# Sixteen gating-unit products spread over two projections instead of sitting in pairs in one of them

### What is the reference?

```python
def _chunked_sgu(u, v, w_spatial, b_spatial, norm_g):
    v = _rmsnorm(v, norm_g)
    vc = v.reshape(B, S // CHUNK, CHUNK, N_GROUPS_B, GROUP_DIM_B)
    w = jnp.where(mask[None], w_spatial, 0.0)
    z = jnp.einsum('gts,bcsgd->bctgd', w, vc) + b_spatial.T[:, :, None]
    return u * z.reshape(B, S, WIDTH_B)
...
    out_b = _chunked_sgu(jax.nn.gelu(u_b), jax.nn.gelu(v_b), ...)
    merged = (jax.nn.sigmoid(g_a) * (out_a @ w_proj_a[l])
              + jax.nn.sigmoid(g_b) * (out_b @ w_proj_b[l]))
    x = x + merged @ w_out[l]
```

### What was edited?

The sixteen `z` units are the same. The eight with the first four groups now stand one behind each of the last eight `ub` units; the eight with the other four groups stand one ahead of each of the first eight `pa` units. Banks 5 and 6, and the two buffers for the biased sum, alternate from one `z` to the next. The eight `vn` instructions stand behind the first eight `ub` units, one each. The waits are counted anew: a `z` of the first four groups waits for 8 `ub` outputs instead of 16, and `pb` for 12 or 16 finished `z` units instead of 8 or 16.

```diff
     d.add(0.1, lambda: o.add('sgu_rs'))
+    def z(i):
+
+        bank = 5 + i % 2
+        o.add('z', i % 8, i // 8, bank=bank, free=o.bank_open[bank], n=i)
+        o.opens(bank, 'zadd')
     for b in range(4):
         for cc in range(2):
             for n in range(2):
                 fm(d, 'ub', (2 * b + cc, n), ubb[b])
-            d.add(0, lambda t=2 * b + cc: o.add('sgu_vn', t))
-
-    def z(tt):
-        for gh in range(2):
-            o.add('z', tt, gh, bank=5 + gh, free=o.bank_open[5 + gh], n=2 * tt + gh)
-            o.opens(5 + gh, 'zadd')
+                if b < 2:
+                    d.add(0, lambda t=4 * b + 2 * cc + n: o.add('sgu_vn', t))
+                else:
+                    d.add(0.3, lambda i=4 * b + 2 * cc + n - 8: z(i))
...
-    zi = 0
+    zi = 8
     for s in seq:
...
                 elif kind == 'pb':
-                    q.wait_ge(H['z_out'], 8 * (p[2] + 1))
+                    q.wait_ge(H['z_out'], 12 + 4 * p[2])
...
                 elif kind == 'z':
                     tt, gh = p
                     q.wait_ge(H['z'], w.n + 1)
-                    q.wait_ge(H['ub'], 16)
+                    q.wait_ge(H['ub'], 8 * (gh + 1))
...
-                    e.tensor_tensor(out=ztmp[gh], in0=psb[w.bank], in1=bspb[:, gh * 512:(gh + 1) * 512],
+                    e.tensor_tensor(out=ztmp[w.n % 2], in0=psb[w.bank], in1=bspb[:, gh * 512:(gh + 1) * 512],
                                     op=ALU.add).then_inc(SEM['zadd'])
                     q.wait_ge(H['zadd'], w.n + 1)
                     uv = uT[:, gh * 4:gh * 4 + 4, tt * 128:(tt + 1) * 128]
-                    e.tensor_tensor(out=uv, in0=ztmp[gh].rearrange("p (g t) -> p g t", g=4), in1=uv,
+                    e.tensor_tensor(out=uv, in0=ztmp[w.n % 2].rearrange("p (g t) -> p g t", g=4), in1=uv,
                                     op=ALU.mult).then_inc(SEM['z_out'])
```

### Where does the old version spend its time?

The page is one execution under the profiler, slowest core; times in us unless marked ns, Lnnn a source line. Parts: engine busy times, 40 slices in busy tenths (PEclk is TensorE's granted clock), DMA queues, the critical chain, the costliest instruction groups (busy, mean ns, idle before and its releaser), DMA issues.

```text
span 2173.9 us, 34824 instructions; the slowest of 8 cores (2149.4 to 2173.9 us)
## 1 busy us (share of the span) xinstructions
PE 2057.4 (95%) x13510; PEld 1207.1 (56%) x13510; DVE 724.0 (33%) x1396; ACT 599.4 (28%) x1053; POOL 142.8 (7%) x273
## 2 busy tenths in 40 slices
PE   3999999699999989998999899999999999999999
PEld 2885444234444444754468744444588644444888
DVE  2431132478888874016542410110111101100111
ACT  3534553578777642240000410000000000000000
POOL 0000001000000000000000000000000000000000
PEclk8999999899999999999999999999999999999999
DMA  8561149453333345832997144444344444443564
GB/s 218 152 108 33 33 78 151 85 90 84 90 92 98 93 107 136 210 69 44 260 228 177 31 87 78 78 78 76 55 74 81 86 78 78 78 78 66 104 118 122
DMA packets 80528, 221.72 MB, mean 102 GB/s; under 512 B 15408, under 2 KB 18096, under 8 KB 78064
## 3 DMA queue, kind: packets, MB, share of 16 engines
q0 software_dynamic: 38736, 137.34, 37.4%
q1 hardware_dynamic: 41632, 82.16, 11.6%
HBM read 328.20 MB, written 29.88 MB: 165 GB/s over the span
## 4 chain that ended last, share of the span: by engine, by line
PE 72%; DVE 12%; issue 4%; DMA 4%; ACT 3%; SPq 3%; DVEq 0%; ACTq 0%; POOL 0%; POOLq 0%
PE ps L1113 55%; PE ps L1124 14%; DVE arena L1503 5%; SPq L1695 3%; ACT arena L1263 2%; DVE arena L1399 1%; PE ps L1172 1%; DVE arena L1539 1%; DMA arena<-w_in 1%; DVE arena L1506 1%; DMA arena<-escr 1%; ACT arena L1303 1%; DMA arena<-arena 1%; PE ps L1145 1%; DVE arena L1543 1%
## 5 line engine op out<-in xcount | busy, mean ns | idle before, releaser
L1113 PE MATMUL ps<-arena 128*128 128x512 bf16 (+2 forms) x8256 | 1569.1, 348 | 2.9 <-DVE arena L1443 2.0
L1113 PEld LDWEIGHTS ps<-arena 128*128 128x128 bf16 (+1 forms) x8256 | 798.9, 98 | 682.1 <-issue 33.2
L1124 PE MATMUL ps<-arena 128*128 128x256 bf16 x2816 | 307.7, 273 | 2.0 <-DVE arena L1623 2.0
L1124 PEld LDWEIGHTS ps<-arena 128*128 128x128 bf16 x2816 | 275.4, 98 | 34.8 <-issue 3.0
L1376 ACT ACTIVATE arena<-ps 128x512 f32<-128x512 f32 x88 | 52.5, 597 | 690.7 <-PE ps L1113 690.7
L1623 DVE TENSOR_TENSOR arena<-ps,arena 128x512 bf16<-128x512 f32 x88 | 60.8, 691 | 540.5 <-PE ps L1113 540.5
L1503 DVE TENSOR_SCALAR_CACHE_REDUCE arena<-arena 128x2048 bf16<-128x2048 f32 (+6 forms) x112 | 172.6, 1541 | 5.4 <-DVE arena L1506 0.3
L1303 ACT ACTIVATE arena<-ps,arena 128x512 bf16<-128x512 f32 (+1 forms) x266 | 156.6, 658 | 56.8 <-PE ps L1172 55.5
L1630 DVE TENSOR_TENSOR arena<-arena,ps 128x256 f32<-128x256 f32 x128 | 53.8, 421 | 255.3 <-PE ps L1124 255.3
L1263 ACT ACTIVATE arena<-arena 128x2048 bf16<-128x2048 f32 x24 | 45.7, 1905 | 246.8 <-DVE arena L1617 228.3
L1323 ACT ACTIVATE arena<-ps,arena 128x512 bf16<-128x512 f32 (+1 forms) x160 | 94.9, 657 | 42.3 <-PE ps L1203 42.1
(11 more groups left out here) (105 smaller groups left out, 834.0 us busy)
## 6 DMA issues: line engine op xcount, KB each, us to landing
arena<-w_in POOLq DMA_DIRECT2D x96, 512.0 KB, 8.5
arena<-w_gate POOLq DMA_DIRECT2D x44, 512.0 KB, 7.0
arena<-w_up POOLq DMA_DIRECT2D x44, 512.0 KB, 6.1
arena<-x_perm SPq DMA_DIRECT2D x16, 1024.0 KB, 6.3
gscr<-arena SPq DMA_DIRECT2D x64, 256.0 KB, 3.4
arena<-gscr SPq DMA_DIRECT2D x64, 256.0 KB, 7.6
arena<-w_down POOLq DMA_DIRECT2D x32, 512.0 KB, 8.0
arena<-x_perm SPq DMA_DIRECT2D x32, 256.0 KB, 14.6
```

Of the source, the lines that this page charges most:

```text
L1113: ins = e.matmul(out, lhs(c), rhs(c), start=(c == 0), stop=(c == u.mms - 1))
L1124: ins = e.matmul(psb[tt][:, 0:256], aT[:, f0 + c, tt * 128:(tt + 1) * 128], slot[:, c, 0:256], start=(f0 + c == 0), stop=(f0 + c == 21))
```

### What were the times without the change?

| | before |
|---|---|
| runs | 2167.12, 2376.49, 2510.53 us (median 2376.49) |
| profiled execution: time; span of the slowest core | 2175.43; 2173.9 us |
| spans of the 8 cores | 2149.4 to 2173.9 us |
| PE busy | 2057.4 us (95%) |
| DVE busy | 724.0 us (33%) |
| ACT busy | 599.4 us (28%) |
| mean granted TensorE clock, per core | 0.988 to 0.994 |

### What was predicted before the run?

TensorE was taken to bound the kernel, losing time only to product pairs waiting for VectorE: 7 x 0.88 = 6.2 us, so 2167 - 6 = 2161 us, likely between 2152 and 2173, with 0.94 for within 2%.

### Faster or slower?

About level: a run takes 0.39% less time than it did.

| | before | after |
|---|---|---|
| all runs: median (lowest to highest, number) | 2171.95 (2159.74 to 2510.53, 22) | 2159.49 (2152.30 to 2447.27, 22) |
| profiled execution: time; span of the slowest core | 2175.43; 2173.9 (core 7) | 2153.31; 2151.7 (core 2) |
| first gating value output to last merging add, each core | 173.7 to 173.8 | 165.3 |

All times are in us. The ratio of the times is 0.9961, with a 95% interval of 0.9944 to 0.9977: a small gain, clear of zero. Of 2167.12 us that is 8.5 us, between 5.0 and 12.1. Runs in which the clock of a die was held down (up to 2447 and 2510 us) are left out of the ratio.

The account below looks back on a forecast made before the run.

Parts of the forecast that it names:

- TensorE paces this part, and loses time only where products stand in pairs: Product stretch: TensorE is the bound and loses time only there, each pair of product units waiting for VectorE.
- the pair waits for the add that frees its bank: Before a pair's second product, TensorE sits idle for 1.01 us until a bias add frees the bank.
- The sum, 0.88 us per pair and 6.2 us in all: Pairs at projection units: 3.38 - 2.50 = 0.88 us waiting each; the first finds banks free, seven pay, 6.2 us.
- 1.89 + 0.61 = 2.50 us is what unit and pair need: TensorE at projections: unit's matmuls 1.89 us plus pair with free banks 0.61 us, against 3.38 us start to start.
- keeps up, narrowly: Projections after the change: VectorE's add, multiply and eviction, about 2.1 us, fit TensorE's product and unit, about 2.2 us.
- Nearly all 6 us reach the end, and transfers could take some back: Behind the stretch: PE is busy for all 38 us, so the gain carries through; DMA engines at 0.88 could reduce it.
- The way to slower: Isolated products each cost PE 1.49 us, 16 costing 24 us against about 11 for eight pairs; about 2180 us, no separate chance.

### Why was the prediction right, and which term was too small?

**TensorE paces this part, and loses time only where products stand in pairs: right.** The stretch from the first gating value output to the last merging add of the projections shrank from 173.8 to 165.3 us on every core, and TensorE's seven waits for a bias add, 7.1 us as the profile counts them, are gone.

**Main cause: VectorE's own time.** A pair of products and a projection unit give VectorE two adds, two multiplies and an eviction. It takes 3.39 us for them, idle for no more than the 0.1 us between an add and its multiply, while TensorE needs 2.18 us, so TensorE was held to VectorE's pace. The change gives eight of the sixteen add-and-multiply chains to the time of the value units, where VectorE had been busy for 8.5 of 50.1 us, and spaces the other eight so that VectorE needs 2.00 us to TensorE's 1.95. What shows it: with the pairs kept and only the multiply cut to a sixteenth, the stretch fell by 6.0 us, while a third bank for the pairs gave 1.2 us and left waits of 1.06 us every 3.39 us. In the kernel after, the first eight products put back in pairs, but behind the value units, made no difference (165.3 to 165.4 us); the other eight put back in pairs, at the projections, cost 4.0 us. The prediction said that the pair waits for the add that frees its bank; that is what the bracket names, but the add is late because VectorE is behind, not because banks are few. The Trainium skill, "Perfetto Trace Analysis", section "Matmuls", advises turning independent matmul groups through different banks so that evacuation overlaps; here the third bank was worth 1.2 of 8.5 us, because the engine that evacuates was full.

**The sum, 0.88 us per pair and 6.2 us in all: the mechanism was right, the size too small.** The step that was mis-sized is "1.89 + 0.61 = 2.50 us is what unit and pair need". Those are lengths of rows, and a row of several matmuls includes the whole recorded length of its last one, which the next unit overlaps: in the kernel after, a product that follows a unit's row of 1.89 us starts 1.73 us after it (984.84 - 983.11). What a thing costs TensorE is read from start to start. There, too, two projection units in a row end 1.73 us apart, as the VectorE instructions that wait for them show, and two value units without a product 3.45 us apart, as ScalarE's outputs show:

```profile
1006.94 0.69 DVE L1606 SCALAR_TENSOR_TENSOR arena<-arena,ps 128x512 f32<-128x512 f32 x1 [0.24 <-PE ps L1116]
...
1008.67 0.69 DVE L1606 SCALAR_TENSOR_TENSOR arena<-arena,ps 128x512 f32<-128x512 f32 x1 [0.24 <-PE ps L1116]
...
946.38 0.60 ACT L1370 ACTIVATE arena<-ps 128x512 bf16<-128x512 f32 x1 [2.86 <-PE ps L1116]
949.83 0.60 ACT L1370 ACTIVATE arena<-ps 128x512 bf16<-128x512 f32 x1 [2.86 <-PE ps L1116]
```

With one product between them the value units are 3.67 us apart, with a pair put there 3.90: a product costs 0.22 us, not 0.3, and a pair 0.45, not 0.61. Unit and pair need 1.73 + 0.45 = 2.18 us, a pair wasted 3.39 - 2.18 = 1.21 us, and seven of them 8.5 us, which is what the stretch lost. The Trainium skill states the same in "TensorE: Matmul & The Clock Gate", section "Step-by-step: what each phase is for": the drain of one matmul overlaps the fill of the next, so the gap between matmuls is set by the columns. This trace agrees: eight 512-column matmuls in 1.73 us are 216 ns each, though the recorded length of one is 0.38 us.

**VectorE "keeps up, narrowly", 2.1 us against TensorE's 2.2: right in effect, not in its numbers.** It is 2.00 us against 1.95, so VectorE is the slower one by 0.05 us per unit. Its eviction starts 0.96 us after the end of the first of the eight units and 1.27 us after the end of the last; TensorE waits for none of it.

**Nearly all 6 us reach the end, and transfers could take some back: right, as far as the runs can tell.** The measured ratio, 0.9961 (0.9944 to 0.9977), is 8.5 us (5.0 to 12.1) of 2167, which cannot tell 6 from 8.5; that the forecast of 2161 us came out owes something to this width, and only the stretch shows the size to be too small. In the traces, the way from the last merging add to the feed-forward stage took 138.9 us before and 140.2 after, as means of the eight cores, so 1.3 us of the 8.5 were given back. Both parts of it lie at the start of the output projection. On all cores of before but one, and on all of after, TensorE stands idle there until weights of w_out arrive: 0.2 to 2.5 us before and 0.8 to 2.5 after, and the stage starts 0.7 us later against the last merging add, as a mean. And on three cores of the kernel after, which had been idle for 2.1, 2.3 and 2.5 us, the granted clock then fell to 0.50 (1.2 GHz): from the first matmul of the stage to the first gate output they took 140.3 to 140.4 us, while the other five, and all eight of before, kept 1.00 and took 138.6 to 138.8. That is 1.6 us on three cores of eight, a mean of 0.6. Whether the earlier arrival of TensorE causes this is not shown: with a third bank and only 1.2 us gained the same way took 140.7 us, with pairs behind the value units and all 8.5 gained 139.3, one execution each.

**The way to slower, each product on its own as dear as a pair: did not happen.** A single product costs 0.22 us where nothing makes it wait.

### What carries over to other kernels?

When an engine waits for a buffer to be freed, look first at whether the engine that frees it has any idle time in that stretch. If it has none, more buffers only postpone the wait; work has to leave that stretch, and a stretch in which that engine sits idle is the place for it. Take the worth of a removed wait from start-to-start distances, with and without the wait, and for a change of under half a per cent use a stretch that both traces show on every core rather than the whole time.

### What did the runs show of the hardware that was not expected?

An independent VectorE instruction began 0.60 us after the start of a 0.68 us one, so the recorded lengths overlap; one that waits for the result of the one before it began 0.79 us after that one's start. Two adds, each with its dependent multiply, and one eviction therefore take 2 x (0.79 + 0.61) + 0.60 = 3.40 us, which is the 3.39 us of the pairs. A multiply cut from 512 to 32 columns went from 0.69 to 0.19 us recorded, and from 0.61 to 0.11 us until the next instruction began, so the distance fell by 0.5 us either way.

An idle time of TensorE did not cost its length alone. On three cores of the kernel after, idle times of 2.1 to 2.5 us ahead of the output projection were followed by a granted clock of 0.50 and a loss of 1.6 us more; on one core of the kernel before, an idle time of 2.5 us at the same place was not, and its clock stayed at 1.00.
